# Splitting the modulation load into a scale half and a shift half, and adding the shift as a row

**Profiler page.** How to read it: one execution, slowest core, us unless ns; L and a number is a source line. 1 busy time by engine, 2 the same in 40 slices (tenths; PEclk the granted TensorE clock), 3 DMA queues, 4 the chain that set the end, 5 groups by cost and what they waited for, 6 DMA issues and landing times.

```text
span 438.1 us, 5721 instructions; the slowest of 8 cores (434.1 to 438.1 us)
## 1 busy us (share of the span) xinstructions
PE 399.7 (91%) x2195; PEld 309.3 (71%) x2195; DVE 337.4 (77%) x488; ACT 255.7 (58%) x350; POOL 80.9 (18%) x69
## 2 busy tenths in 40 slices
PE   0379899999999999999899988999999999999993
PEld 0264678678877766788677767677678888888872
DVE  0384566998699999983799991879894999889694
ACT  3772465486931120627786644877473988787681
POOL 1000410000064585370078800000000000000000
PEclk9999999999999999999999999999996999999998
DMA  7999934845202883552975535998996699899951
GB/s 202 318 337 324 294 121 145 265 53 98 67 1 96 287 274 111 172 206 105 308 256 202 194 134 173 333 329 325 316 337 218 236 329 331 305 323 290 334 203 48
DMA packets 24569, 98.55 MB, mean 225 GB/s; under 512 B 1899, under 2 KB 6102, under 8 KB 18398
## 3 DMA queue, kind: packets, MB, share of 16 engines
q1 hardware_dynamic: 24184, 98.10, 69.1%
q10 hardware_dynamic: 358, 0.09, 0.1%
HBM read 96.09 MB, written 2.10 MB: 224 GB/s over the span
## 4 chain that ended last, share of the span: by engine, by line
PE 66%; DMA 15%; DVE 10%; ACT 4%; SPq 2%; issue 2%; DVEq 0%; ACTq 0%
PE pp L902 17%; PE pp L904 16%; PE pp L903 16%; DMA region<-in_w_ada 7%; DVE rounded L464 5%; DMA region<-in_w_ffn_down 4%; DMA region<-in_w_both_uq 4%; PE pp L897 2%; PE pp L1059 2%; PE pp L1140 1%; PE pp L1155 1%; PE pp L1128 1%; PE pp L1130 1%; PE pp L1175 1%; PE pp L921 1%
## 5 line engine op out<-in xcount | busy, mean ns | idle before, releaser
L902 PE MATMUL pp<-rounded,rounded 128*128 128x512 f32 (+2 forms) x404 | 161.2, 399 | 2.3 <-DVE rounded L464 1.4
L904 PE MATMUL pp<-rounded,rounded 128*128 128x512 f32 (+2 forms) x404 | 155.1, 384 | 0.0
L903 PE MATMUL pp<-rounded,rounded 128*128 128x512 f32 (+2 forms) x404 | 154.9, 384 | 0.0
L464 DVE TENSOR_TENSOR rounded<-region,rounded 128x1024 fp32r<-128x1024 f32 (+1 forms) x114 | 136.9, 1251 | 19.5 <-ACT rounded L456 19.2
L456 ACT ACTIVATE rounded<-region 128x1024 fp32r<-128x1024 f32 (+1 forms) x118 | 116.2, 1028 | 40.0 <-PE pp L904 31.2
L902 PEld LDWEIGHTS pp<-rounded,rounded 128*128 128x128 f32 x404 | 75.9, 188 | 29.6 <-issue 11.4
L903 PEld LDWEIGHTS pp<-rounded,rounded 128*128 128x128 f32 x404 | 76.0, 188 | 15.5 <-issue 1.7
L904 PEld LDWEIGHTS pp<-rounded,rounded 128*128 128x128 f32 x404 | 75.8, 188 | 15.5
L1487 DVE TENSOR_SCALAR_CACHE_REDUCE region<-region,ss 128x1024 bf16<-128x1024 f32 x32 | 40.9, 1279 | 1.1
L897 PE MATMUL pp<-ident,region 128*128 128x128 f32 x178 | 27.8, 313 | 10.4 <-DVE region L1360 5.6
L897 PEld LDWEIGHTS pp<-ident,region 128*128 128x128 f32 x178 | 23.9, 162 | 17.4 <-DVE region L1360 10.3
(11 more groups left out here) (239 smaller groups left out, 487.4 us busy)
## 6 DMA issues: line engine op xcount, KB each, us to landing
region<-in_w_ada SPq DMA_DIRECT2D x24, 1024.0 KB, 10.9
region<-in_w_in SPq DMA_DIRECT2D x17, 1024.0 KB, 7.0
region<-in_w_gate_up SPq DMA_DIRECT2D x16, 1024.0 KB, 7.7
region<-in_w_ffn_down SPq DMA_DIRECT2D x11, 1024.0 KB, 15.0
region<-in_w_gate_up SPq DMA_DIRECT2D x8, 768.0 KB, 7.4
region<-in_x SPq DMA_DIRECT2D x9, 512.0 KB, 10.8
region<-in_w_out SPq DMA_DIRECT2D x4, 1024.0 KB, 13.9
region<-in_w_branch_rec SPq DMA_DIRECT2D x2, 1024.0 KB, 8.1
```

The lines of the kernel that those rows point to most:

```text
L464: engine.tensor_tensor(p["lo"], p["raw"], p["hi"].bitcast(F32), ALU.subtract).then_inc(lo_dve if name == "dve" else lo_pool, 1)
L902: pe.matmul(out, ah, bh, start=start, stop=False)
L903: pe.matmul(out, ah, bl, start=False, stop=False)
L904: return pe.matmul(out, al, bh, start=False, stop=stop)
```

**Old kernel.**

| what | before |
|---|---|
| median of 3 runs | 439.24 us (438.11 to 462.52) |
| the profiled execution's own time | 439.8 us |
| its span on the slowest core | 438.1 us (cores: 434.1 to 438.1) |
| TensorE matmuls busy | 399.7 us, 91% of the span |
| VectorE busy | 337.4 us, 77% |
| ScalarE busy | 255.7 us, 58% |
| GpSimd busy | 80.9 us, 18% |
| bytes moved by DMA | 98.55 MB, mean 225 GB/s |
| chain that ended last | PE 66%, DMA 15%, DVE 10%, ACT 4% |

**Task.**

```python
def rmsnorm(x, w):
    xf = x.astype(jnp.float32)
    y = xf * lax.rsqrt(jnp.mean(xf * xf, axis=-1, keepdims=True) + EPS)
    return (y * w.astype(jnp.float32)).astype(x.dtype)

c_act = jax.nn.silu(c)
mod = (c_act @ w_ada[layer] + b_ada[layer])[:, None, :]
sh1, sc1, g1, sh2, sc2, g2 = jnp.split(mod, 6, axis=-1)
h = rmsnorm(x, norm1_w[layer]) * (1.0 + sc1) + sh1
proj = h @ w_in[layer]
cq, k, v, ki, wi, rq, rf, ri, rg, gates = jnp.split(proj, IN_POINTS, axis=-1)
cq = rmsnorm(cq, q_norm_w[layer])
q = (cq @ w_uq[layer]).reshape(B, S, N_ATTN_HEADS, ATTN_HEAD_DIM)
qi = (cq @ w_uq_idx[layer]).reshape(B, S, N_IDX_HEADS, IDX_HEAD_DIM)
...
attn = dsa_attention(q, k, v, qi, ki, wi, rel_bias)
y_attn = attn @ w_branch_attn[layer]
rec = hgrn2(rq, rf, ri, lower_bounds[layer]).astype(x.dtype)
rec = rmsnorm(rec, rec_norm_w[layer]).reshape(B, S, REC_WIDTH) * jax.nn.silu(rg)
y_rec = rec @ w_branch_rec[layer]
g_attn, g_rec = jnp.split(jax.nn.sigmoid(gates), 2, axis=-1)
mixed = (g_attn * y_attn + g_rec * y_rec) @ w_out[layer]
x = x + g1 * mixed
h2 = rmsnorm(x, norm2_w[layer]) * (1.0 + sc2) + sh2
ffn = (jax.nn.silu(h2 @ w_ffn_gate[layer]) * (h2 @ w_ffn_up[layer])) @ w_ffn_down[layer]
x = x + g2 * ffn
return rmsnorm(x, final_norm_w)
```

**Patch.**

- `w_ada`'s first 2048 columns are loaded as two halves, each in four chunks of two channel tiles: first the scale half (columns 1024 to 2047), then the weights `first`, then the shift half. The row sums of each half fill all four strips (two channel tiles at a time, two column halves each) and become eight columns of `mod` through `two_rows`, which adds two strips.
- All 392 columns of `first` (latent 256, index weights 8, index keys 128) are scaled by ScalarE and VectorE. The latent product takes `h_hi`, `h_lo` of the own tile, without scale or shift, and scaled weights, in the same loop as the index keys. The separately modulated own tile and its splits go away, and so does GpSimd's share of the splits.
- The shift's contribution to the latent is summed into strips (`sum_shift`), copied to SBUF and added to the latent's bank by one matmul with a matrix of ones. Index keys, keys and values get theirs as columns, as before.
- The sums of the shift half stand between the steps of that loop. The first three products of keys and values move ahead of the index queries and the fourth ahead of the first index logits. All `keep_turning` matmuls in this part go.
- `bias8` takes an addressed region of its own, which also holds `kv_lo` until keys and values are done; its load waits for `keys_used`. `rf` can be loaded once the shift's sum has read `first`.

The diff, cut to its core (moved addresses, removed semaphores and smaller copies left out):

```diff
-    for k in range(KD):
-        chunk(("ada1", k), ("A2", "A3", "A0", "A1", "C0", "S0", "S1", "V1")[k], (1, 2 * D), rows_of(w_ada, k, 1, 0, 2 * D), summed=(rows_summed, k + 1))
-    tenant["C0"] = (shift_full, 3)
+    tenant["E0"] = (tr_full, 2 * KD)
+    for i, slot in enumerate(("A2", "A3", "S0", "C0", "S1", "V1", "C0", "E0")):
+        chunk(("ada1", i), slot, (2, D), rows_of(w_ada, 2 * (i % 4), 2, 0 if i >= 4 else D, D), summed=(rows_summed, i + 1))
     for q in range(2):
-        chunk(("first", q), f"R{q}", (4, W_FIRST), rows_of(T["w_first"], 4 * q, 4, 0, W_FIRST), [2 * W_FIRST] * 2, FIRST_RING, ("pool",))
+        chunk(("first", q), f"R{q}", (4, W_FIRST), rows_of(T["w_first"], 4 * q, 4, 0, W_FIRST), [2 * W_FIRST] * 2)
+    for e, p in enumerate(pieces):
+        p.update(hi=at_r(FIRST_RING[e], 2 * W_FIRST), lo=at_r(O_X + 2 * W_FIRST * e, 2 * W_FIRST))
+        split_tenant[FIRST_RING[e]] = e + 1
+    tenant["R0"] = tenant["R1"] = (shift_full, 1)
...
-        load(*[("ada1", k) for k in range(KD)])
-        sp.wait_ge(rows_summed, 6)
-        load(("first", 0), ("first", 1), "kv", "uq")
-        sp.wait_ge(rows_summed, 7)
+        load(*[("ada1", i) for i in range(4)], ("first", 0), ("first", 1))
+        sp.wait_ge(rows_summed, 3)
+        load(*[("ada1", i) for i in range(4, 8)], "kv", "uq")
+        sp.wait_ge(rows_summed, 8)
...
+        sp.wait_ge(keys_used, KD)
...
+        for g in range(12):
+            x_hi(g)
+        keep_mod_rows(0)
+        x_hi(12)
+        act.wait_ge(mod_ready, 1)
+        for q in range(2):
+            c = chunks[("first", q)]
+            act.wait_ge(slot_full[c["slot"]], c["full"])
+            for k in range(4 * q, 4 * q + 4):
+                first_weights_hi(k)
+                if k in (1, 3, 5):
+                    x_hi(13 + k // 2)
+        keep_mod_rows(1)
         act.wait_ge(slot_full[chunks["kv"]["slot"]], chunks["kv"]["full"])
         for k in range(2):
             kv_weights_hi(k)
+        act.wait_ge(shift_full, 1)
+        act.activation(shift_rows[:, 0:W_FIRST], bank[7][:, 0:W_FIRST], ACT.Copy).then_inc(rows_kept, 1)
+        for k in range(2, 4):
+            kv_weights_hi(k)
         act.wait_ge(tile_done, 1)
         act.activation(cqn, bank[6][:, 0:LORA], ACT.Square, accum_out=ss[:, 16:17]).then_inc(squared, 1)
+        act.wait_ge(shift_full, 2)
+        act.activation(shift_rows[:, W_FIRST:], bank[7][:, 0:2 * P], ACT.Copy).then_inc(rows_kept, 1)
...
-        def sum_rows(k):
-            c = chunks[("ada1", k)]
+        def sum_rows(i):
+            c = chunks[("ada1", i)]
             pe.wait_ge(slot_full[c["slot"]], c["full"])
-            for s in range(4):
-                last = pe.matmul(bank[7][32 * s:32 * s + 32, :], c_wide[:, k, :], c["dst"][:, 0, s * HALF:(s + 1) * HALF], start=k == 0, stop=k == KD - 1)
+            for e in range(2):
+                for hf in range(2):
+                    strip, cols = slice(64 * e + 32 * hf, 64 * e + 32 * hf + 32), slice(hf * HALF, (hf + 1) * HALF)
+                    last = pe.matmul(bank[7][strip, :], c_wide[:, 2 * (i % 4) + e, :], c["dst"][:, e, cols], start=i % 4 == 0, stop=i % 4 == 3)
             last.then_inc(rows_summed, 1)
 
-        turn_x(range(0, 12))
+        def columns(half):
+            pe.wait_ge(rows_kept, half + 1)
+            for j in range(4):
+                last = pe.matmul(bank[7][:, 0:8].rearrange("p (h j) -> p h j", j=4)[:, :, j], mod_rows[:, j * P:(j + 1) * P], two_rows[:, :], start=True, stop=True)
+            last.then_inc(cols_full, 1)
+
+        def sum_shift(out, rows_of_k):
+            for k in range(KD):
+                s = k % 4
+                last = pe.matmul(out[32 * s:32 * s + 32, :], s_wide[:, k, :], rows_of_k(k), start=k < 4, stop=k >= 4)
+            last.then_inc(shift_full, 1)
+
+        turn_x(range(0, 9))
         pe.wait_ge(wide_ready, 1)
         sum_rows(0)
         sum_rows(1)
-        turn_x(range(12, 16))
-        for k in range(2, KD):
-            sum_rows(k)
-            keep_turning((0, 0, 0, 5, 9, 3)[k - 2], 5)
-
-        pe.wait_ge(consts_ready, 2)
+        turn_x(range(9, 11))
+        sum_rows(2)
+        turn_x(range(11, 12))
+        sum_rows(3)
+        turn_x(range(12, 13))
         pe.wait_ge(brow_ready, 1)
-        pe.wait_ge(rows_kept, 1)
-        for j in range(4):
-            last = pe.matmul(bank[6][:, 0:16].rearrange("p (s j) -> p s j", j=4)[:, :, j], mod_rows[:, j * P:(j + 1) * P],
-                             ident[:, :].rearrange("p (s i) -> p s i", i=32)[:, :, 0], start=True, stop=True)
-        last.then_inc(cols_full, 1)
-        keep_turning(3, 5)
-
-        def sum_shift(columns, rows_of_k):
-            for k in range(KD):
-                s = k % 4
-                last = pe.matmul(bank[7][32 * s:32 * s + 32, columns], s_wide[:, k, :], rows_of_k(k), start=k < 4, stop=k >= 4)
-            last.then_inc(shift_full, 1)
-
-        pe.wait_ge(wide_ready, 2)
-        for q in range(2):
-            c = chunks[("first", q)]
-            pe.wait_ge(slot_full[c["slot"]], c["full"])
-        sum_shift(slice(0, P), lambda k: first_weights(k)[0][:, SPLIT:])
-        keep_turning(9, 5)
+        columns(0)
+        turn_x(range(13, 16))
 
         own = slice(OWN * P, SEQ)
         for k in range(KD):
             _, hi, lo = first_weights(k)
-            pe.wait_ge(lo_pool, k // 2 + 1)
-            pe.wait_ge(own_lo_ready, k // 4 + 1)
-            last = product(bank[6][:, 0:SPLIT], own_hi[:, k, :], own_lo[:, k, :], hi[:, 0:SPLIT], lo[:, 0:SPLIT], k == 0, k == KD - 1)
-        last.then_inc(tile_done, 1)
-        pe.wait_ge(slot_full[chunks["kv"]["slot"]], chunks["kv"]["full"])
-        sum_shift(slice(P, 3 * P), lambda k: kv_weights(k)[0])
-
-        pe.wait_ge(slot_full[chunks["uq"]["slot"]], chunks["uq"]["full"])
-        w_uq = shaped(pieces[chunks["uq"]["pieces"][0]]["raw"], (4, 512))
-        for k in range(KD):
-            _, hi, lo = first_weights(k)
             pe.wait_ge(scaled_lo, k + 1)
+            pe.wait_ge(x_lo_ready, KD + k + 1)
             for hf in range(2):
                 cols = slice(hf * HALF, (hf + 1) * HALF)
-                last = product(bank[4 + hf], hi[:, SPLIT:], lo[:, SPLIT:], h_hi[:, k, cols], h_lo[:, k, cols], k == 0, k == KD - 1)
+                product(bank[4 + hf], hi[:, SPLIT:], lo[:, SPLIT:], h_hi[:, k, cols], h_lo[:, k, cols], k == 0, k == KD - 1)
+            last = product(bank[6][:, 0:SPLIT], h_hi[:, k, own], h_lo[:, k, own], hi[:, 0:SPLIT], lo[:, 0:SPLIT], k == 0, False)
             if k % 2:
                 last.then_inc(ring_used, 1)
-            if k == 1:
-                pe.wait_ge(rows_kept, 2)
-                for j in range(3):
-                    last = pe.matmul(bank[7][:, j:j + 1], shift_rows[:, j * P:(j + 1) * P], ones[:, 0:1], start=True, stop=True)
-                last.then_inc(shift_full, 1)
-            if k == 4:
-                pe.wait_ge(cqn_ready, 1)
-                pe.wait_ge(shift_ready, 1)
-                for m in range(2):
-                    last = pe.transpose(bank[7][:, m * P:(m + 1) * P], cqn[:, m * P:(m + 1) * P], ident[:, :])
-                last.then_inc(cqt_full, 1)
+            if 2 <= k < 6:
+                sum_rows(k + 2)
             if k == 6:
-                pe.wait_ge(cq_step, 3)
-                for m in range(4):
-                    for i in range(2):
-                        last = pe.matmul(bank[6][:, m * P:(m + 1) * P], w_uq[:, i, m * P:(m + 1) * P], cqT[:, i, :], start=i == 0, stop=i == 1)
-                last.then_inc(qi_full, 1)
-        for m in range(4):
-            for i in range(2):
-                last = pe.matmul(bank[7][:, m * P:(m + 1) * P], w_uq[:, 2 + i, m * P:(m + 1) * P], cqT[:, i, :], start=i == 0, stop=i == 1)
-        last.then_inc(ring_used, 1)
+                columns(1)
+        pe.wait_ge(wide_ready, 2)
+        sum_shift(bank[7][:, 0:W_FIRST], lambda k: first_weights(k)[0])
+
+        def shift_own():
+            pe.wait_ge(rows_kept, 3)
+            pe.matmul(bank[6][:, 0:SPLIT], ones[:, :], shift_rows[:, 0:SPLIT], start=False, stop=True).then_inc(tile_done, 1)
+            pe.wait_ge(slot_full[chunks["kv"]["slot"]], chunks["kv"]["full"])
+            sum_shift(bank[7][:, 0:2 * P], lambda k: kv_weights(k)[0])
+
+        def shift_columns():
+            pe.wait_ge(rows_kept, 4)
+            for j in range(3):
+                last = pe.matmul(bank[7][:, j:j + 1], shift_rows[:, SPLIT + j * P:SPLIT + (j + 1) * P], ones[:, 0:1], start=True, stop=True)
+            last.then_inc(shift_full, 1)
+
+        w_uq = shaped(pieces[chunks["uq"]["pieces"][0]]["raw"], (4, 512))
+
+        def turn_latent():
+            pe.wait_ge(cqn_ready, 1)
+            pe.wait_ge(shift_ready, 1)
+            for m in range(2):
+                last = pe.transpose(bank[7][:, m * P:(m + 1) * P], cqn[:, m * P:(m + 1) * P], ident[:, :])
+            last.then_inc(cqt_full, 1)
+
+        def queries():
```

(138 more changed lines are left out.)

**Effect.** Slower: a run takes 1.3% more time than it did.

The changed kernel is slower: its executions take 1.0129 times as long as those of the kernel before, with a 95% interval of 1.0097 to 1.0161. On a median of 438.93 us of before that is 5.7 us more. Its two comparable executions took 443.98 and 445.83 us.

What follows compares the result with a forecast made beforehand. The prediction took TensorE to bound the kernel nearly to its end: 7.8 us of fill and 3.5 us idle go, 0.8 us of added work and 2.5 us of new waiting come back, so 439.2 - 8 = 431.2 us, range 427 to 438 us.

Steps and rivals of the forecast that it cites:

- TensorE's fill of 7.8 us: In the modulation part, before the first index logits: the 58 filling matmuls, 7.8 us of TensorE, can go.
- its idle 3.5 us between 40 and 60 us: TensorE's standstill while it waits for the modulation: 3.5 us can go, as index keys and latent start earlier.
- The wider shift sum and the product of ones: On TensorE up to the first index logits: these two add back an estimated 0.8 us, leaving 10.5 us gained.
- The chain of the eight heads: ScalarE's relus and VectorE's adding of index heads: starts only about 3 us earlier, as it waits for the queries.
- 2.5 us of new waiting of TensorE: Before the recurrence's products: 2.5 us of the 10.5 us gained on TensorE is lost again to new waiting.
- After that TensorE bounds the kernel: From the recurrence's products nearly to the kernel's end: TensorE is the bound, so a gain of 8 us passes through.
- The other side: Around the scaled weights: without fill the clock halves some 10 us, VectorE's chain keeps its times; nothing gained, 441 us.

**Why the prediction was wrong.**

**The main cause.** The changed kernel is 1.3% (5.7 us) slower because products of keys and values, which nothing waits for at that point, were put on TensorE ahead of two things that the other engines wait for: the shift's columns, which start at 68.40 us instead of 61.80 us, and the index queries, which start at 72.97 us instead of 69.64 us. With them the long chain of ScalarE and VectorE (norm of the latent, exponential of the recurrence's bounds, rounding of the queries, relu and adding of eight heads, sums and rests of h) is 3.9 us late: the reciprocal of the bounds starts at 81.05 us instead of 77.16 us. TensorE, 3.3 us ahead at the start of the recurrence's products, stops for 6.1 us at the turning of the values and then runs at half clock for a while, which costs 2.7 us more on the slowest core. With the shift's columns ahead of all products of keys and values, and only one instead of three of these ahead of the queries (the others between and behind the index logits), the chain was 2.9 us earlier, the queries started at 69.48 us and the kernel took 438.96 us, 1.0018 of before (1.0003 to 1.0033). With the order kept and the wait filled by matmuls of zeros the clock stayed up and the ratio was 1.0077 instead of 1.0129.

Point by point:

- *TensorE's fill of 7.8 us and its idle 3.5 us between 40 and 60 us can go.* Right. The fill is gone and the idle time there fell to 0.55 us.
- *The wider shift sum and the product of ones add 0.8 us.* Mis-sized: these two add 0.9 and 0.6 us. More came in that the forecast put at nothing: 1.0 us of columns (now made twice), 0.6 us of row sums (8.3 against 7.7 us) and 0.6 us of the 48 first matmuls of 512-column products (20.3 against 19.7 us); such a matmul takes 0.50 instead of 0.39 us where it follows another kind. In all, TensorE's busy time up to the recurrence fell by 3.7 us, not by 7.0, so about 4.1 us came in against the 7.8 us of fill taken out; 0.4 us of it isn't tracked down.
- *The chain of the eight heads starts about 3 us earlier, as it waits for the queries.* This is the step that failed. The forecast named the right chain and gave it the wrong sign: it is 3.9 us later. It let the queries take part in TensorE's saved time, where the change had moved key and value products ahead of them: they start 3.3 us later. And the queries aren't what the chain waits for in the trace. It waits for the shift's columns, 6.6 us later than before behind two products of keys and values, through VectorE's and ScalarE's orders: the exponential of the recurrence's bounds, with its table load, stands ahead of the rounding of the queries, which starts at 76.47 us though the first half of the queries was written at 74.9 us.
- *2.5 us of new waiting of TensorE comes back before the recurrence's products.* 3.5 us did (4.5 against 1.0 us), and 6.1 us more came inside them, at the turning of the values, which the forecast didn't look at. Before, the values had been ready about 1 us before TensorE reached them; a lead of 3.3 us and a chain 3.9 us late add to that.
- *After that TensorE bounds the kernel, and what stands there passes through.* Right, with the other sign: 5.5 us behind at 135.93 us, 5.5 us at 194.71 us, 6.0 us in the span.
- *The other side: without the fill, the clock halves around the scaled weights, the VectorE chain keeps its old times and the time is 441 us.* The clock did halve, but at about 112 us, in the new wait; around the scaled weights, from 35 to 60 us, it is 1.00 in every window, as real work now keeps TensorE busy there. And the chain didn't keep its times, but came 3.9 us late. That the 441 us are nearer to the result than the forecast is luck.

Was it the late shift that held the chain back? At most in small part. With the row of ones left out (the latent then lacks the shift's part, and is complete 6 us earlier) and the order kept, the time from the shift half's columns of `mod` to the queries fell only from 16.1 to 15.6 us: the row isn't it. But VectorE still waited for the shift's columns there (5.6 us). With the order repaired, the reciprocal of the bounds starts at 78.17 us: 2.9 us of the 3.9 us are the order of the products. The 1.0 us left is no more than series differ by; in it TensorE waits 0.6, 0.5 and 1.1 us between the steps that lead from the shift's sum to the queries. Whether an earlier shift half would win something there wasn't tried, and neither was moving the shift's columns without the queries, or the exponential behind the rounding of the queries.

Why was nothing gained even with the order repaired? Because the chain of VectorE and ScalarE isn't earlier than before (the reciprocal at 78.17 against 77.16 us). Before, the values were ready 1 us before TensorE reached them (109.4 and 110.4 us); now TensorE gets there first, waits 1.8 us and turns them at 110.43 us, as before. TensorE's shorter work turned into waits: 7.4 us between 60 and 115 us against 1.0 us before.

**What to carry to other kernels.**

When work is taken from the busiest engine, first find the chain of the other engines that meets it next, and ask whether that chain's first link comes earlier. Follow it through the order of each engine: here the queries waited behind an exponential, and the latent's norm behind a copy of columns that it doesn't use. Work that nothing waits for yet (keys and values here) belongs behind work that starts a long chain elsewhere (the shift's columns and the queries), even when it fills the engine's pauses. A lead of an engine that must then wait in order can cost more than it brought, since after the pause it may restart at half clock; an instruction that waits for another engine should stand where that engine's result is ready, and moving it must not delay what follows its reader.

**What the runs showed of the hardware.**

- In a pause of TensorE of 6.1 us the granted clock fell, and stayed at 0.50 for about 6 us: 2.7 us lost on the slowest core, 1.4 to 2.8 us on the eight cores. A pause of 1.8 us (the kernel with the order repaired) left the clock at 1.00. With both the order and the turning changed, a pause of about 2 us left it at 1.00 on one core and was followed by 0.50 on another, in the same execution.
- Products of zeros into an open accumulation kept the clock at 1.00 through a wait of 6.1 us. A float32 product of 128 by 124 columns is two instructions, about 0.11 us each: 44 took 9.8 us.
- The switch of ScalarE to the exponential delays it by the table load of 1.28 us alone: the load starts at 74.21 us and the exponential at 75.50 us. The Trainium skill, page "ScalarE: Activation LUTs", section "What ACT_TABLE_LOAD costs", has about 1283 ns for the load, which agrees, and a further drain of about 1380 ns for each switch, which this trace doesn't show: the exponential starts 1.29 us after the load does. Here the measurement decides.
